# Six of eleven weight units of each gated down-projection by Strassen's identity, with the weight sums on GpSimd

## What was changed

In units 2 to 7 of both gated down-projections the eight block products are replaced by the seven of Strassen's identity (Winograd's form). A unit is taken as 2 x 2 blocks of weights (128 x 512 each) and 2 x 2 blocks of activations (128 x 128 each). GpSimd forms four differences of weight blocks for each such unit, ScalarE and VectorE split three of them and one plain block into high and low in parts, besides 1536 of the 2048 columns; VectorE forms the four activation sums during the gate and up product. Four of the seven products gather in `tb` banks over the six units, and VectorE folds them into `x` with eight additions after unit 7. The slots of these units are loaded again once TensorE has used them, not once `wlo` is made, since sums are written into `raw`. Left out below are the hunks that only rename or share semaphores.

```diff
@@ -50,6 +50,9 @@
+SEVEN, SEVEN_AT = 6, 2
 U_IN = 0
...
@@ -160,6 +163,16 @@
         xs_h, xs_l = xs[:, 0:4:3, :], xs[:, 1:3, :]
+        raw_r = at("raw_r", [SLOTS, UNIT], o_raw, F32R)
+        wlo_f = at("wlo_f", [SLOTS, UNIT], o_lo)
+        ysum = at("ysum", [SEVEN * 3 * P], o_sc + 2048)
+        ysum_l = at("ysum_l", [SEVEN * 3 * P], o_sc + 2048, F32R)
+        ysum_h = at("ysum_h", [SEVEN * 3 * P], o_sc + 2048 + SEVEN * 3 * P, F32R)
+        wsum_at = (o_sc + 2048 + SEVEN * 6 * P, o_sc + 8192, o_xh, o_xh + 1024, o_xl, o_xl + 1024)
+        wsum = [at(f"wsum{i}", [1024], o) for i, o in enumerate(wsum_at)]
+        wsum_l = [at(f"wsum_l{i}", [1024], o, F32R) for i, o in enumerate(wsum_at)]
+        usum = at("usum", [3, 512], o_sc)
...
@@ -348,6 +361,24 @@
+        def w_lo_count(e, i, part):
+            return y_lo_count(e, SEVEN) + 3 * i + part
+        def w_hi_count(e, i, part):
+            return y_hi_count(e, 2 * SEVEN) + 3 * i + part
+        def y_lo_count(e, n):
+            return 3 + 4 * SEVEN * e + n
+        def y_hi_count(e, n):
+            return 3 + (5 * SEVEN + 1) * e + n
+        def sums_count(e, n):
+            return 2 + (4 * SEVEN + 8) * e + n
+        def is_seven(U):
+            return any(SEVEN_AT <= U - u < SEVEN_AT + SEVEN for u in (U_DOWN0, U_DOWN1))
         OUT_END = {1: U_GLU0, 2: U_KVQ, 3: U_GLU1, 4: U_MIX, 5: gu(0) + 15, 6: gu(1), 7: gu(1) + 15, 8: TOTAL}
...
@@ -376,15 +407,30 @@
                 sp.dma_start(raw[:, u, :], stream[u]).then_inc(raw_ready[u], 16)
-            groups = TOTAL // SLOTS - 1
-            with sp.Fori(0, groups) as t:
-                for j in range(SLOTS):
-                    sp.wait_ge(lo_ready, SLOTS * t + j + 1)
-                    sp.dma_start(raw[:, j, :], stream[SLOTS * t + (SLOTS + j)]).then_inc(raw_ready[j], 16)
-            for u in range(SLOTS * (groups + 1), TOTAL):
-                sp.wait_ge(lo_ready, u - SLOTS + 1)
-                sp.dma_start(raw[:, u % SLOTS, :], stream[u]).then_inc(raw_ready[u % SLOTS], 16)
+            def rounds(a, b):
+                with sp.Fori(a, b) as t:
+                    for j in range(SLOTS):
+                        sp.wait_ge(lo_ready, SLOTS * t + j + 1)
+                        sp.dma_start(raw[:, j, :], stream[SLOTS * t + (SLOTS + j)]).then_inc(raw_ready[j], 16)
+            def singles(a, b):
+                for u in range(SLOTS * (a + 1), min(SLOTS * (b + 1), TOTAL)):
+                    if is_seven(u - SLOTS):
+                        sp.wait_ge(unit_used, u - SLOTS + 1)
+                    else:
+                        sp.wait_ge(lo_ready, u - SLOTS + 1)
+                    sp.dma_start(raw[:, u % SLOTS, :], stream[u]).then_inc(raw_ready[u % SLOTS], 16)
+            at_round = 0
+            for d in (U_DOWN0, U_DOWN1):
+                a, b = (d + SEVEN_AT) // SLOTS, (d + SEVEN_AT + SEVEN - 1) // SLOTS + 1
+                rounds(at_round, a)
+                singles(a, b)
+                at_round = b
+            rounds(at_round, TOTAL // SLOTS - 1)
+            singles(TOTAL // SLOTS - 1, TOTAL // SLOTS)
             for m in range(M):
...
@@ -457,7 +503,24 @@
             pool.tensor_tensor(stat[:, 68:70], stat[:, 66:68], mhalf[:, 0:2], ALU.pow).then_inc(a_r, 1)
+            def sums(e, U0):
+                for i in range(SEVEN):
+                    U = U0 + SEVEN_AT + i
+                    s, n = U % SLOTS, 13 + 4 * (SEVEN * e + i)
+                    b12, b11, b22, b21 = (raw[:, s, 512 * b:512 * b + 512] for b in range(4))
+                    t1, t2, t4 = wlo_f[:, s, 0:512], wsum[i][:, 0:512], wsum[i][:, 512:1024]
+                    pool.wait_ge(raw_ready[s], 16 * (U // SLOTS + 1))
+                    pool.wait_ge(unit_used, U - SLOTS + 1)
+                    pool.tensor_tensor(t1, b12, b11, ALU.subtract).then_inc(made, 1)
+                    pool.wait_ge(made, n + 1)
+                    pool.tensor_tensor(t2, b22, t1, ALU.subtract).then_inc(made, 1)
+                    pool.tensor_tensor(b12, b22, b12, ALU.subtract).then_inc(made, 1)
+                    pool.wait_ge(made, n + 2)
+                    pool.tensor_tensor(t4, b21, t2, ALU.subtract).then_inc(made, 1)
             root(1)
+            sums(0, U_DOWN0)
             root(2)
...
@@ -475,7 +538,9 @@
             root(3)
+            sums(1, U_DOWN1)
             pool.wait_ge(g_lo, 2 * CTF)
+            pool.wait_ge(unit_used, U_DOWN1 + SEVEN_AT + SEVEN)
             pool.dma_start(frow[:, :], fin_row.to_broadcast([P, D])).then_inc(f_row, 16)
...
@@ -541,7 +606,21 @@
                     act.wait_ge(unit_used, U - SLOTS + 1 + 4 * t)
-                act.activation(whi[:, s, :], raw[:, s, :], ACT.Copy).then_inc(hi_ready, 1)
+                c0 = 512 if is_seven(U) else 0
+                act.activation(whi[:, s, c0:UNIT], raw[:, s, c0:UNIT], ACT.Copy).then_inc(hi_ready, 1)
+            def sums_hi(e, U0, i):
+                if not 0 <= i < SEVEN:
+                    return
+                U = U0 + SEVEN_AT + i
+                s, n = U % SLOTS, 13 + 4 * (SEVEN * e + i)
+                act.wait_ge(made, n + 1)
+                act.activation(whi[:, s, 0:512], wlo_f[:, s, 0:512], ACT.Copy).then_inc(side_hi, 1)
+                act.wait_ge(lo_ready, U + 1)
+                act.wait_ge(made, n + 3)
+                act.activation(raw_r[:, s, 512:1024], raw[:, s, 0:512], ACT.Copy).then_inc(side_hi, 1)
+                act.wait_ge(made, n + 4)
+                act.activation(raw_r[:, s, 1024:2048], wsum[i][:, :], ACT.Copy).then_inc(side_hi, 1)
...
@@ -677,6 +756,18 @@
+                def kept_part(j, t=0):
+                    act.wait_ge(g_tr, CTF * e + j + 1 + 2 * t)
+                    c = bass.ds(3 * P * (j - SEVEN_AT + 2 * t) + 2 * P, P)
+                    act.activation(ysum[:, c], tb[j % 2][:, P:2 * P], ACT.Copy).then_inc(side_hi, 1)
+                def keep_seven(j, t=0):
+                    i = j - SEVEN_AT
+                    act.wait_ge(side_made, sums_count(e, 4 * i + 4) + 8 * t)
+                    act.activation(yth[:, bass.ds((2 * j + 4 * t) * SEQ, 512)], tb[j % 2][:, :], ACT.Copy).then_inc(g_hi, 1)
+                    c = bass.ds(3 * P * (i + 2 * t), 3 * P)
+                    act.activation(ysum_h[:, c], ysum[:, c], ACT.Copy).then_inc(side_hi, 1)
                 hi(U0 + 2)
...
@@ -685,18 +776,30 @@
                 keep(1)
-                with act.Fori(0, (CTF - 3) // 2) as t:
+                with act.Fori(0, SEVEN // 2) as t:
                     for j in (3, 4):
                         silu(j - 1, t)
                         hi(U0 + 2 * j + 2, t)
                         hi(U0 + 2 * j + 3, t)
-                    keep(2, t)
-                    keep(3, t)
+                    kept_part(2, t)
+                    kept_part(3, t)
+                    keep_seven(2, t)
+                    keep_seven(3, t)
+                for j in (9, 10):
+                    silu(j - 1)
+                    hi(U0 + 2 * j + 2)
+                    hi(U0 + 2 * j + 3)
+                keep(8)
+                keep(9)
                 silu(CTF - 1)
                 hi(U0 + 2 * CTF + 2)
                 keep(CTF - 1)
                 for j in range(1, CTF):
                     hi(U0 + 2 * CTF + j + 2)
+                    sums_hi(e, U0 + 2 * CTF, j - 1)
+                    if j == CTF - 3:
+                        act.wait_ge(unit_used, U0 + 2 * CTF + SEVEN_AT + SEVEN)
+                        act.activation(usum[:, 0, :], tb[0][:, :], ACT.Copy).then_inc(side_hi, 1)
...
@@ -1054,7 +1157,44 @@
                 dve.wait_ge(hi_ready, U + 1 + 4 * t)
-                dve.tensor_tensor(wlo[:, s, :], raw[:, s, :], whi[:, s, :], ALU.subtract).then_inc(lo_ready, 1)
+                c0 = 512 if is_seven(U) else 0
+                dve.tensor_tensor(wlo[:, s, c0:UNIT], raw[:, s, c0:UNIT], whi[:, s, c0:UNIT],
+                                  ALU.subtract).then_inc(lo_ready, 1)
+            def sums_lo(e, U0, i):
+                if not 0 <= i < SEVEN:
+                    return
+                U = U0 + SEVEN_AT + i
+                s, n = U % SLOTS, 13 + 4 * (SEVEN * e + i)
+                dve.wait_ge(made, n + 2)
+                dve.wait_ge(side_hi, w_hi_count(e, i, 1))
+                dve.tensor_tensor(wlo[:, s, 0:512], wlo_f[:, s, 0:512], whi[:, s, 0:512], ALU.subtract).then_inc(side_lo, 1)
+                dve.wait_ge(side_hi, w_hi_count(e, i, 2))
+                dve.tensor_tensor(raw_r[:, s, 0:512], raw[:, s, 0:512], raw_r[:, s, 512:1024],
+                                  ALU.subtract).then_inc(side_lo, 1)
+                dve.wait_ge(side_hi, w_hi_count(e, i, 3))
+                dve.tensor_tensor(wsum_l[i][:, :], wsum[i][:, :], raw_r[:, s, 1024:2048], ALU.subtract).then_inc(side_lo, 1)
+            def fold_sums(e, U0):
+                p1, p5, p6, p7 = (tb[b][:, :] for b in range(4))
+                u2, u4, u3 = (usum[:, i, :] for i in range(3))
```

(98 more changed lines are left out.)

## What the kernel has to compute

```python
D_MODEL, SEQ, FFN_HIDDEN = 1024, 256, 2816

def _swiglu_ffn(x, g_norm, w_gate_up, w_down):
    h = _rms_norm(x, g_norm)
    gate, up = jnp.split(h @ w_gate_up, 2, axis=-1)
    return (jax.nn.silu(gate) * up) @ w_down

for layer in range(DEPTH):            # first block
    x = x + mixer(x)                  # a spatial mixer, then attention
    x = x + _swiglu_ffn(x, ffn_norm[layer], ffn_w_gate_up[layer], ffn_w_down[layer])
```

## The kernel as it stood

| | before |
|---|---|
| time, median of 3 | 1224.91 us |
| profiled execution's own time | 1225.39 us |
| its span in the trace | 1223.6 us |
| TensorE matmul busy | 1215.1 us (99%), 7135 instructions |
| VectorE busy | 817.6 us (67%) |
| ScalarE busy | 645.2 us (53%) |
| GpSimd busy | 51.3 us (4%) |
| granted TensorE clock | 0.999 of full speed |
| DMA | 220.35 MB, 180 GB/s on average; a 1 MB unit lands 5.0 us after its issue (median) |
| TensorE's share of the chain that ended last | 90% |

### One profiled run, no edit

One profiled execution on the slowest core, in us unless ns is written; L12 is line 12 of the kernel. 1 busy time (PEld: TensorE's weight loads), 2 busy tenths in 40 slices (PEclk: granted clock), 3 DMA queues, 4 the chain that ended last, 5 costly groups with the idle time before them and its releaser, 6 DMA issues.

```text
span 1223.6 us, 17770 instructions
## 1 busy us (share of the span) xinstructions
PE 1215.1 (99%) x7135; PEld 1054.7 (86%) x7135; DVE 817.6 (67%) x951; ACT 645.2 (53%) x771; POOL 51.3 (4%) x101
## 2 busy tenths in 40 slices
PE   9999999999999999999999999999999999999998
PEld 7888888888899888888888889999888888999986
DVE  5566464454486685454558986988836998698863
ACT  7655354344266654444448556555535755566641
POOL 2000000000010000000010020000001011000000
PEclk9999999999999999999999999999999999999999
DMA  9644544545554345554745444455564435555550
GB/s 340 236 171 171 208 164 181 205 179 202 203 188 166 130 142 204 204 198 153 250 145 172 138 167 164 156 203 189 191 228 156 138 103 184 190 178 187 191 190 35
DMA packets 32564, 220.35 MB, mean 180 GB/s; under 512 B 3888, under 2 KB 4048, under 8 KB 6768
## 3 DMA queue, kind: packets, MB, share of 16 engines
q1 hardware_dynamic: 29888, 212.33, 48.8%
q0 software_dynamic: 1664, 5.41, 1.3%
q10 hardware_dynamic: 944, 1.64, 0.4%
HBM read 218.31 MB, written 1.05 MB: 179 GB/s over the span
## 4 chain that ended last, share of the span: by engine, by line
PE 90%; DVE 7%; POOL 1%; DMA 1%; issue 0%; ACT 0%; ACTq 0%; POOLq 0%; DVEq 0%
PE acc L1655 21%; PE acc L1657 21%; PE acc L1656 21%; PE tb L2255 3%; PE tb L2254 3%; PE tb L2252 3%; PE acc L2255 3%; PE acc L2254 3%; PE acc L2252 3%; PE tb L1683 3%; DVE cacc L1379 3%; DVE wlo L1057 2%; PE acc L1893 1%; PE acc L1895 1%; PE acc L1896 1%; POOL stat L483 1%
## 5 line engine op out<-in xcount | busy, mean ns | idle before, releaser
L1057 DVE TENSOR_TENSOR wlo<-raw,whi 128x2048 fp32r<-128x2048 f32 x198 | 449.4, 2288 | 205.9 <-ACT whi L544 205.9
L544 ACT ACTIVATE whi<-raw 128x2048 fp32r<-128x2048 f32 x198 | 373.7, 1909 | 116.2 <-PE acc L1657 103.8
L1655 PE MATMUL acc<-whi,xth 128*128 128x512 f32 x704 | 279.6, 397 | 0.2 <-DVE xtl L1114 0.2
L1657 PE MATMUL acc<-whi,xtl 128*128 128x512 f32 x704 | 274.5, 390 | 0.0
L1656 PE MATMUL acc<-wlo,xth 128*128 128x512 f32 x704 | 274.1, 389 | 0.0
L1655 PE MATMUL acc<-whi,yth 128*128 128x512 f32 x512 | 201.7, 394 | 0.7 <-DVE ytl L1498 0.7
L1657 PE MATMUL acc<-whi,ytl 128*128 128x512 f32 x512 | 199.2, 389 | 0.0
L1656 PE MATMUL acc<-wlo,yth 128*128 128x512 f32 x512 | 198.9, 389 | 0.0
L1657 PEld LDWEIGHTS acc<-whi,xtl 128*128 128x128 f32 x704 | 132.1, 188 | 28.2
L1655 PEld LDWEIGHTS acc<-whi,xth 128*128 128x128 f32 x704 | 132.2, 188 | 28.0 <-issue 1.7
L1656 PEld LDWEIGHTS acc<-wlo,xth 128*128 128x128 f32 x704 | 132.3, 188 | 25.7
(11 more groups left out here) (315 smaller groups left out, 1631.2 us busy)
## 6 DMA issues: line engine op xcount, KB each, us to landing
raw<-in_stream SPq DMA_DIRECT2D x200, 1024.0 KB, 5.0
rb<-in_rel_rows POOLq DMA_DIRECT2D x8, 256.0 KB, 3.1
x<-in_x_in ACTq DMA_DIRECT2D x4, 256.0 KB, 7.6
raw<-in_stream SPq DMA_DIRECT2D x2, 512.0 KB, 9.2
gs_sb<-in_gs_row POOLq DMA_DIRECT2D x1, 1024.0 KB, 8.3
frow<-in_fin_row POOLq DMA_DIRECT2D x2, 512.0 KB, 3.9
raw<-in_stream SPq DMA_DIRECT2D x2, 256.0 KB, 6.7
ws_sb<-in_ws_t POOLq DMA_DIRECT2D x1, 512.0 KB, 7.3
```

The costliest lines, as they stand in the source:

```text
L544: act.activation(whi[:, s, :], raw[:, s, :], ACT.Copy).then_inc(hi_ready, 1)
L1057: dve.tensor_tensor(wlo[:, s, :], raw[:, s, :], whi[:, s, :], ALU.subtract).then_inc(lo_ready, 1)
L1655: pe.matmul(o, xh, wh, start=first, stop=False)
L1657: return pe.matmul(o, xl, wh, start=False, stop=last)
```

## Expected

TensorE was taken to bound the kernel. Dropped matmuls save 8.2 us (1216.7 us if nothing else waits), and stalls of 6 us per projection add 12, so about 4 us slower: 1229 us, range 1216.5 to 1243.

## Measured

The edit cost 1.9% of the run time.

The changed kernel takes 1248.48 us (median of four runs, 1247.76 to 1249.08) against 1224.91 us: 23.6 us more, a ratio of 1.0192 with a 95% interval of 1.0174 to 1.021. The forecast was 1229 us, at most 1243.

What follows compares the result with a forecast made beforehand.

Steps and rivals of the forecast that it cites:

- The matmuls that go: Gated down-projections: three of 24 matmuls dropped, 0.68 us from each of twelve units, 8.2 us in all, all on the path.
- What takes the time: Splits and differences beside TensorE: a GpSimd operation and a VectorE subtraction with both inputs in SBUF shut each other out.
- The size per unit: VectorE's splits of 4.35 us and GpSimd's differences of 4.4 us, serialised, ask about 8.7 us of the pair per unit.
- The step that failed: Stall per projection: 3 us if the start-up parts of GpSimd's and VectorE's instructions overlap, 9 us if not, likeliest 6 us.
- the lead of the buffers: Sums begin one unit ahead of the projection and only six units have them, so the lead absorbs much.
- The 9 us: Stall per projection without overlap: 22 us of sums for five units and 27 us of VectorE's splits against 40 us.
- The 27 us: VectorE's splits from a projection's first unit to the last one with sums, set with 22 us of sums against 40 us.
- The slots: Raw weight slots in the down-projections, released by TensorE instead of by the split, add little.
- The other side: Strongest opposite case: VectorE mostly wins, GpSimd's work fits in its gaps within the lead, nearly all saving stays, 1217.5 us.
- The fold: After the six units with sums: eight additions of 0.69 us each hide under three remaining units.
- The range: Whole kernel: 1216.5 to 1243 us; faster by over 0.2% 0.40, within 0.2% 0.12, slower 0.48.

## Afterwards

### Why the prediction was wrong

The kernel became 23.6 us slower, where 4 us were forecast. The cause is that GpSimd's subtractions, which read SBUF, and VectorE's subtractions with two SBUF inputs do not run side by side but in turns: with GpSimd kept as busy but reading nothing, the kernel took 1221.9 us instead of 1248.5.

- **The matmuls that go.** The prediction saved three of 24 matmuls per unit, 8.2 us in all at 0.227 us each. The rate held: with GpSimd's four subtractions per unit replaced by memsets, TensorE did not wait for weights, and a projection was 3.13 and 3.06 us shorter, of 4.1; TensorE's wait behind the fold, below, takes 0.6 and 0.8 us of what is missing.
- **What takes the time.** The prediction named the right mechanism: GpSimd instructions that read SBUF and VectorE instructions with two SBUF inputs run one after the other. This is the main cause of the measured 23.6 us. With the memsets, which kept GpSimd busy as long and read nothing, VectorE was busy 37.5 us less over both projections (865.8 against 903.3 us). The Trainium skill ("SBUF — State Buffer", Who interferes with whom) states this exclusion; by that rule the trace agrees, with each VectorE subtraction of the stretch lengthened by 1.09 us.
- **The size per unit** was close: 8.7 us of paired work was estimated, 8.38 us measured. A GpSimd subtraction takes 1.29 us alone, not the 1.1 estimated; it keeps VectorE away for 1.09 of them.
- **The step that failed** is the stall per projection: "If the start-up parts of the two overlap, I get 3 us of stall per projection, if not, 9 us", and 6 us taken as the likeliest. It was 14 us (10.1 us longer, although 4.1 us of matmuls went); about 13.2 us of it came from the reads, as the norm behind each projection starts 13.2 and 13.3 us later with them than without. Two things were wrong in it. Overlap was credited: of the 1.26 us from one subtraction to the next all but 0.17 are added to VectorE's time. And the lead of the buffers was credited with too much room. The 9 us were 22 us of sums less 13 us that VectorE's 27 us of splits leave of 40 us. In the trace the room is 4.4 us. From 285.76 us on, when seven of the 24 subtractions are made, VectorE has 17 instructions in a row that each wait once for GpSimd: 17 x 1.09 = 18.5 us. In the kernel with the memsets it stands idle 2.52 + 0.67 + 1.21 = 4.4 us in that stretch, for a slot to be loaded, and this is all that could absorb anything. The difference, 14.1 us, is what the traces show: VectorE's last part of the last such unit ends at 329.1 us with the reads and at 315.1 us with the memsets, 14.0 us apart. A mean of work against time, 49 against 40 us, hides when the room comes: another 7.8 us of VectorE's idle time lie between 274.5 and 285.8 us, but GpSimd can start only at 275.26 us, when TensorE has used the slot that it needs, and gets no more than those seven subtractions done by then. (The 27 us stand there without a working; five such units at 4.35 us and two plain ones at 2.29 make 26.3.)
- **The slots**, now released by TensorE, were said to add little. That held: GpSimd, once started, never waits for a slot in the changed kernel, and with the memsets TensorE never waits for a split.
- **The other side**, that VectorE mostly wins and GpSimd's work fits in its gaps, did not happen: neither engine won, they took turns, and VectorE had no gaps from 286 to 329 us.
- **The fold** into the residual was said to hide under three remaining units. It nearly does. Eight additions and two splits keep VectorE from adding the first accumulator to `x` until 0.24 us after TensorE's last matmul ahead of the transposes that read it has begun (331.21 against 330.97 us, with the memsets); in the kernel before, the addition begins 0.93 us ahead of that matmul (333.96 against 334.89). TensorE waits 0.5 to 0.8 us for it per projection in every variant that has the fold; in the kernel before it does not wait there.
- **Not foreseen at all**: 2.0 to 2.15 us in the last layer, in code that was not touched (see the last section).
- **The range** put too much on the fast side. By the prediction's own reasoning, no overlap gave 9 us per projection, 1235 us, and the true stall lay beyond that; 1216.5 us as the lower end would have needed the exclusion not to be there, against a row that showed it.

### What to carry to other kernels

Putting subtractions on GpSimd brought nothing here, since VectorE's own instructions have two SBUF inputs: count the SBUF-reading instructions of both engines in one sum, at GpSimd's price. Four differences cost VectorE 4 x 1.09 us of its time when GpSimd made them, and 4 x 0.6 us when it made them itself, which left the kernel at 1240.4 us instead of 1248.5, still 15.1 us slower than the kernel before. Work that only writes is different: memsets on GpSimd of the same length cost VectorE nothing. And hold the sum against the time of one TensorE unit (4.8 us here, against 8.38 for the two engines in turns), not against the mean of the whole stage.

### What was unexpected in the hardware

The two engines alternate strictly. With work queued on both, neither got two turns in a row: in the first projection each of the 17 VectorE instructions that start from 285.76 to 319.38 us waited for one GpSimd subtraction (1.09 us), whatever its own width, and each subtraction from 287 us on for one VectorE instruction. Short instructions therefore pay most in proportion: a 512-wide one went from 0.69 to 1.77 us, a 1536-wide one from 1.76 to 2.84 us.

In the last layer TensorE stands idle once for 2.0 to 2.15 us in a group of small products (64 x 32), put down to "issue", that is, with nothing that the profile shows to wait for. It does so in the changed kernel and in its two variants (memsets in place of GpSimd's subtractions; the differences on VectorE), and not in the kernel before, nor in that kernel with 48 subtractions on GpSimd that nothing needs. Why is open; the three traces show only that it goes with the changed program, and not with GpSimd's subtractions. In the variant with the differences on VectorE the granted clock behind that gap was 0.56 for 3.9 us, with a matmul every 0.43 us, which cost another 1.6 us there: the last layer became 3.76 us longer, in the other two 2.07 and 2.18.
